# Reordering the first five tiles of a hybrid decoder layer, with identity matmuls in TensorE's first waits

**Profile.** How to read it: one execution, slowest core, us unless ns; L and a number is a source line. 1 busy time by engine, 2 the same in 40 slices (tenths; PEclk the granted TensorE clock), 3 DMA queues, 4 the chain that set the end, 5 groups by cost and what they waited for, 6 DMA issues and landing times.

```text
span 543.0 us, 13493 instructions; the slowest of 8 cores (539.3 to 543.0 us)
## 1 busy us (share of the span) xinstructions
PE 511.0 (94%) x5092; PEld 343.4 (63%) x5092; DVE 282.0 (52%) x578; ACT 292.2 (54%) x567; POOL 257.8 (47%) x268
## 2 busy tenths in 40 slices
PE   2879969998999999999999999999999999999995
PEld 1368535878545757676675857676674857676572
DVE  3645365534133436656474745646474745646453
ACT  2563534564531464656556564656556564756471
POOL 5490533254562453625455363635446363535441
PEclk9989998999999999999999999999999999999998
DMA  8999997982153222333323222333322223313001
GB/s 165 207 162 187 170 172 145 170 147 97 39 136 112 104 54 67 97 61 108 59 89 63 68 57 71 97 61 108 59 88 44 86 59 70 98 21 102 7 40 40
DMA packets 42081, 51.39 MB, mean 95 GB/s; under 512 B 31201, under 2 KB 31329, under 8 KB 42018
## 3 DMA queue, kind: packets, MB, share of 16 engines
q1 hardware_dynamic: 36416, 31.61, 21.5%
q0 software_dynamic: 4896, 18.38, 20.0%
q10 hardware_dynamic: 706, 0.54, 0.5%
HBM read 51.73 MB, written 8.39 MB: 111 GB/s over the span
## 4 chain that ended last, share of the span: by engine, by line
PE 88%; DVE 3%; ACT 3%; issue 2%; POOL 2%; ACTq 1%; DVEq 0%; POOLq 0%
PE pb L388 31%; PE pb L377 28%; PE po L489 19%; PE pb L434 2%; PE pb L464 1%; PE po L450 1%; PE po L453 1%; PE pb L423 1%; PE pb L521 1%; DVE t L973 1%; POOL edk L1140 1%; PE pb L501 1%; PE pb L409 1%; PE pb L505 1%; DVE St L905 1%
## 5 line engine op out<-in xcount | busy, mean ns | idle before, releaser
L377 PE MATMUL pb<-wi_bg,hT 128*128 128x512 bf16 x256 | 59.5, 387 | 4.3 <-DVE Qsb L963 4.3
L388 PE MATMUL pb<-hT,wi_ag 128*128 128x128 bf16 x1024 | 61.4, 222 | 0.0
L388 PEld LDWEIGHTS pb<-hT,wi_ag 128*128 128x128 bf16 x1024 | 59.9, 99 | 0.2
L388 PE MATMUL pb<-hT,wi_au 128*128 128x128 bf16 x1024 | 59.9, 219 | 0.0
L377 PE MATMUL pb<-wi_v,hT 128*128 128x512 bf16 x256 | 59.8, 385 | 0.0
L388 PEld LDWEIGHTS pb<-hT,wi_au 128*128 128x128 bf16 x1024 | 58.1, 98 | 1.2
L377 PE MATMUL pb<-wi_av,hT 128*128 128x512 bf16 x256 | 57.9, 379 | 0.0
L1177 POOL TENSOR_TENSOR xr<-xr,t 128x1024 f32<-128x1024 f32 x15 | 35.2, 2348 | 38.1 <-DVE t L973 38.1
L1140 POOL TENSOR_TENSOR edk<-cs 128x256 f32<-128x256 f32 (+1 forms) x44 | 41.1, 965 | 24.4 <-DVE cs L872 24.4
L1149 POOL TENSOR_SCALAR Sb<-St,EX 128x256 bf16<-128x256 f32 x64 | 29.8, 484 | 36.2 <-ACT EX L678 21.4
L1163 POOL TENSOR_TENSOR usg<-usg,t 128x1024 f32<-128x1024 f32 x13 | 30.7, 2361 | 33.2 <-DVE t L945 33.2
(11 more groups left out here) (191 smaller groups left out, 955.2 us busy)
## 6 DMA issues: line engine op xcount, KB each, us to landing
xr<-x SPq DMA_DIRECT2D x16, 512.0 KB, 4.4
out<-xr SPq DMA_DIRECT2D x15, 512.0 KB, 2.9
xn<-x SPq DMA_DIRECT2D x12, 512.0 KB, 5.3
wreg<-w_out POOLq DMA_DIRECT2D x2, 2048.0 KB, 21.6
wi_v<-w_in POOLq DMA_DIRECT2D x2, 1024.0 KB, 21.0
wi_bg<-w_in POOLq DMA_DIRECT2D x2, 1024.0 KB, 33.0
wi_av<-w_in POOLq DMA_DIRECT2D x2, 1024.0 KB, 36.8
wi_au<-w_in POOLq DMA_DIRECT2D x2, 1024.0 KB, 44.8
```

The source lines that it names most:

```text
L377: ins = te.matmul(pt[:, :], lhsT=hT[:, c, :], rhs=wi[what][:, c, :], start=(c == 0), stop=(c == 7))
L388: ins = te.matmul(pt[:, j * 128:(j + 1) * 128], lhsT=wi[what][:, c, j * 128:(j + 1) * 128], rhs=hT[:, c, :], start=(c == 0), stop=(c == 7))
```

**Old kernel.**

| Measured | Value |
|---|---|
| Time, median of 3 (lowest to highest) | 543.16 us (543.02 to 543.48) |
| The profiled execution: its own time, and the span of its slowest core | 544.03 us, 543.0 us |
| TensorE busy in the span | 511.0 us (94%) |
| TensorE busy, 200 to 543 us of the span | 335.8 of 343.0 us |
| Granted TensorE clock at 35 to 40, 80 to 90, 130 to 140 us (share of full) | 0.70, 0.83, 0.83 |
| First transpose of TensorE starts | 10.19 us |
| Each of the two matmul pairs that spread b_s | 2.07 us, at 11.1 and 13.5 us |
| Wait of one transpose of bo (L472) for VectorE | 1.0 us |
| Load of w_s, from issue (33.94 us) to landing | 20.3 us |

**Computes.**

```python
def hybrid_layer(x, ...):                 # x: (8, 2048, 1024), w_in: (1024, 6160)
    h = rmsnorm(x, pre_g)
    z = h @ w_in                          # a_u, a_v, a_gate 1024; b_q, b_k 512; b_v, b_gate 1024; b_lr 16
    # A: in chunks of 128 tokens, 8 groups of 128 channels
    a_out = gelu(a_u) * (tril(w_s) @ layernorm(gelu(a_v)) + b_s) * silu(a_gate)
    # B: gated linear attention, 4 heads, chunks of 64 tokens
    log_a = log_sigmoid(b_lr @ w_a2 + b_a2) / 16
    o = gla_chunked(b_q, b_k, b_v, log_a)             # S_t = diag(a_t) S_(t-1) + k_t v_t^T
    b_out = rmsnorm(o, b_norm_g) * silu(b_gate)
    return x + rmsnorm(concat(a_out, b_out) @ w_out, post_g)
```

**Patch.**

- TensorE: 16 matmuls of the identity by itself into `po` ahead of the first transposes, and 8, 6 and 10 further on. The two spreads of b_s go behind the transposes of tiles 2 and 3. The two constant parts leave the attention loop and stand around au of tile 0; each transpose of bo goes about one step later.
- ScalarE: the copies of the low-rank result of tile 3 and log_decay(2) go ahead of the decays of tile 0; the copies of b_s go behind v of tiles 0 and 1; the norm of v goes ahead of the SiLU of the tile before.
- DMA: b_s and w_a2 are issued by SyncE; the small parameters wait for bg0, w_s for bg1, x of tile 4 for ag1.
- GpSimd: the two maskings of w_s go into the attention loop. VectorE follows suit, with tile 4's norm one step later.

```diff
 # TensorE
+        def keep_running(n):
+            for i in range(n):
+                te.matmul(po[:, 0:128], lhsT=identb[:, :], rhs=identb[:, :], start=True, stop=True)
         te.wait_ge(s_ident, 1)
+        keep_running(16)
         transposed_h(0)
-        spread_b_s(0)
+        keep_running(8)
         low_rank(0)
-        spread_b_s(1)
         transposed_h(1)
...
         gate(0)
+        keep_running(6)
         low_rank(1)
+        keep_running(10)
         by_token("v0", 0)
...
         transposed_h(2)
+        spread_b_s(0)
         transposed_h(3)
+        spread_b_s(1)
         low_rank(2)
...
         for t in range(G):
             by_token("bg0", t)
+            if t > 1:
+                transposed_bo(t - 2)
             by_token("bg1", t)
-            if t in (1, 2):
-                constant_part(t - 1)
             attend(t)
-            if t > 0:
-                transposed_bo(t - 1)
         by_token("av0", 0)
+        transposed_bo(G - 2)
         by_token("av1", 0)
+        constant_part(0)
         by_feature("au0", 0)
         transposed_bo(G - 1)
+        constant_part(1)
         by_feature("au1", 0)
 # ScalarE
         copy_v(0, 1)
+        copy_b_s(0)
+        copy_b_s(1)
         copy_lr(2)
+        copy_lr(3)
+        log_decay(2)
         decays_q(0)
+        copy_v(0, 2)
         decays_k(0)
-        copy_v(0, 2)
-        log_decay(2)
-        copy_lr(3)
+        log_decay(3)
         copy_v(0, 3)
-        log_decay(3)
...
+            filled(se, "sp1", t - 1)
+            norm_v(t)
             silu_a(t - 1)
-            norm_v(t)
 # SyncE
         load_xn(0)
+        sy.dma_start(out=bsr, in_=b_s[:, :]).then_inc(ld_bs, 16)
...
-        sy.wait_ge(ld_w["k"], 16)
+        sy.wait_ge(ld_w["bg0"], 16)
         sy.dma_start(out=bng[:, :], in_=bn_g[:, :]).then_inc(ld_bng, 16)
...
+        sy.wait_ge(ld_w["bg1"], 16)
         sy.dma_start(out=flat(wTf), in_=w_s[:, :]).then_inc(ld_wT, 16)
         sy.wait_ge(s_Q, 2)
+        sy.wait_ge(ld_w["ag1"], 16)
         load_xn(G)
 # GpSimd
-        ge.wait_ge(ld_wT, 16)
-        ge.tensor_tensor(out=wTb[:, :, :], in0=wTf[:, :, :], in1=tril, op=ALU.mult)
-        ge.tensor_tensor(out=wTf[:, :, :], in0=wTf[:, :, :], in1=tril, op=ALU.mult).then_inc(s_wTf, 1)
         scaled_state(0)
         for t in range(G):
             if t + 1 < G:
                 scaled_state(t + 1)
             root_o(t)
+            if t == 1:
+                ge.wait_ge(ld_wT, 16)
+                ge.tensor_tensor(out=wTb[:, :, :], in0=wTf[:, :, :], in1=tril, op=ALU.mult)
+            if t == 2:
+                ge.tensor_tensor(out=wTf[:, :, :], in0=wTf[:, :, :], in1=tril, op=ALU.mult).then_inc(s_wTf, 1)
```

More of the change, by code:

```diff
@@ L56, in list_of_uses @@
     uses = []
-    uses += [("hT", 0), ("Bs", 0), ("lr", 0), ("Bs", 1), ("hT", 1), ("gl", 0), ("lr", 1), ("v0", 0), ("gl", 1), ("v0", 1)]
-    uses += [("hT", 2), ("hT", 3), ("lr", 2), ("v0", 2), ("gl", 2), ("lr", 3), ("v0", 3), ("gl", 3)]
+    uses += [("hT", 0), ("lr", 0), ("hT", 1), ("gl", 0), ("lr", 1), ("v0", 0), ("gl", 1), ("v0", 1)]
+    uses += [("hT", 2), ("Bs", 0), ("hT", 3), ("Bs", 1), ("lr", 2), ("v0", 2), ("gl", 2), ("lr", 3), ("v0", 3), ("gl", 3)]
     uses += [("q", 0), ("q", 1), ("q", 2), ("q", 3), ("k", 0), ("k", 1), ("kdT", 0), ("sc", 0), ("k", 2), ("v1", 0), ("kdT", 1), ("sc", 1),
@@ L61, in list_of_uses @@
     for t in range(G):
-        uses += [("bg0", t), ("bg1", t)]
-        uses += [("Q", t - 1)] if t in (1, 2) else []
+        uses += [("bg0", t)] + ([("boT", t - 2)] if t > 1 else []) + [("bg1", t)]
         uses += [("o0", t), ("o1", t)] if t in (0, 2) else []
         uses += [("kv0", t), ("kv1", t)]
-        uses += [("boT", t - 1)] if t else []
-    uses += [("av0", 0), ("av1", 0), ("au0", 0), ("boT", G - 1), ("au1", 0)]
+    uses += [("av0", 0), ("boT", G - 2), ("av1", 0), ("Q", 0), ("au0", 0), ("boT", G - 1), ("Q", 1), ("au1", 0)]
     for t in range(1, G):
         uses += [("av0", t), ("av1", t), ("au0", t), ("au1", t), ("sp0", t - 1), ("sp1", t - 1), ("ag0", t - 1), ("ag1", t - 1)]
-        uses += [("hT", G)] if t == 1 else []
+        uses += [("hT", G)] if t == 2 else []
     uses += [("lr", G), ("sp0", G - 1), ("sp1", G - 1), ("ag0", G - 1), ("ag1", G - 1), ("gl", G), ("v0", G)]
@@ L309, in sp_program @@
         load_xn(0)
-        sy.wait_ge(ld_w["k"], 16)
+        sy.dma_start(out=bsr, in_=b_s[:, :]).then_inc(ld_bs, 16)
+        sy.wait_ge(s_fill, FILL["wa2f"])
+        for g in range(4):
+            sy.dma_start(out=wa2f[32 * g:32 * g + 16, :], in_=w_a2[:, :]).then_inc(ld_wa2, 16)
+        sy.wait_ge(ld_w["bg0"], 16)
         sy.dma_start(out=bng[:, :], in_=bn_g[:, :]).then_inc(ld_bng, 16)
@@ L578, in pe_program @@
             by_feature("ag1", t - 1)
-            if t == 1:
+            if t == 2:
                 transposed_h(G)
@@ L747, in act_program @@
         se.dma_start(out=nba2[:, :], in_=b_a2[:, :]).then_inc(ld_ba2, 16)
[L748 to L751, removed]
         se.wait_ge(s_konst, 2)
@@ L755, in act_program @@
         square_x(1)
-        copy_b_s(0)
         copy_lr(0)
-        copy_b_s(1)
         se.wait_ge(s_nba2, 1)
@@ L793, in act_program @@
         gelu_v(0)
-        square_x(G)
         gelu_u(0)
@@ L799, in act_program @@
             gelu_u(t)
+            filled(se, "sp1", t - 1)
+            norm_v(t)
             silu_a(t - 1)
-            norm_v(t)
+            if t == 1:
+                square_x(G)
         copy_lr(G)
@@ L1011, in dve_program @@
         take_q(1)
+        take_k(0)
         take_q(2)
-        take_k(0)
         take_q(3)
@@ L1020, in dve_program @@
         ve.wait_ge(ld_bng, 16)
-        ve.wait_ge(ld_lnb, 16)
-        ve.wait_ge(s_Bs, 2)
         for t in range(G):
             update_state(t)
-            if t in (1, 2):
-                add_constant_part(t - 1)
             mean_o(t)
@@ L1030, in dve_program @@
             normed_o(t)
+        ve.wait_ge(ld_lnb, 16)
+        ve.wait_ge(s_Bs, 2)
+        add_constant_part(0)
         take_boT(G - 1)
+        add_constant_part(1)
         stats_v(0)
-        mean_x(G)
         ve.wait_ge(ld_lng, 16)
         for t in range(1, G):
-            if t == 1:
+            stats_v(t)
+            if t == 2:
+                mean_x(G)
+            gate_sum(t - 1, 0)
+            if t == 2:
                 scale_x(G)
-            stats_v(t)
-            gate_sum(t - 1, 0)
-            if t == 1:
                 take_hT(G)
@@ L1203, in pool_program @@
         load_weights(("av1", "au0"))
+        ge.wait_ge(s_Bs, 2)
         decay_differences(1)
@@ L1221, in pool_program @@
         root_v(0)
-        root_x(G)
         for t in range(1, G):
             root_v(t)
+            if t == 2:
+                root_x(G)
             gated_u(t - 1)
```

**Predicted.** In the first 140 us TensorE's waits and the lower clock after some stretch the time; later TensorE is nearly always busy. Waits of 9.6 and 1.0 us plus 4.7 of clock give 15.3, less 3 to 4: 12 gained, 531 us, range 526.5 to 537.

**Effect.** New time over old: 0.9881, so faster.

The changed kernel takes 536.8 us (536.4 to 537.92) against 543.32 us, a ratio of 0.9881 (95% interval 0.9865 to 0.9896): 6.5 us faster, where 12 were forecast. The time lies inside the range, close to its upper edge. Run again later, beside the last experiment, it took 537.02 us against 544.77 us, a ratio of 0.9857 (0.9837 to 0.9877).

The account below looks back on a forecast made before the run.

Parts of the forecast that it names:

- This step, forecast at 1.9 + 1.6 = 3.5 us: Last spatial matmuls: 1.9 us wait for the norm of v goes; last ag takes 3.74 instead of 5.36 us, saving 1.6.
- The wait of gate 3 and the slow q: Start: gate 3's 3.4 us wait for ScalarE's low-rank copy goes, and q regains 1.4 us lost to the lower clock.
- The identity matmuls, which I had counted as nothing: Start: they quicken the first projections, but tiles 2 and 3 still arrive by DMA, so nothing was counted.
- The spread of b_s ahead of tile 2's low rank, named as a cost: Start: b_s matmuls now stand just ahead of low_rank 2; part of the 3 to 4 us taken off.
- The other cost named: q's earlier start meets GpSimd decay differences that hardly move; part of the 3 to 4 us taken off.
- The attention stage, forecast at 4.3 + 1.0 us of waits and 1.7 us of slow matmuls: bg of tiles 2 and 3: 4.3 us bank waits go; later bo transposes free 1.0; tile 3's bg regains 1.7.
- The strongest way to end slower: w_s, loaded only after bg1, stalls GpSimd and attention by 15 us, weights then late: 546 us; chance of slower 0.04.

Follow-up runs that it names:

- the last experiment: The changed kernel without the matmuls of the identity by itself and with another bank for the first av half: 534.73 us, ratio 0.9821.

**Why the forecast had the direction right and twice the size.**

**Main cause of the gain.** The kernel became 6.5 us faster because TensorE reaches the first output matmul earlier, at 130.43 instead of 137.55 us in the mean of the cores. About half of the gain is one move: ScalarE now norms v ahead of the SiLU of the tile before. With that order alone put back the kernel took 540.37 us, 3.6 us more than the changed kernel's 536.8 and 3.5 more than a kernel that keeps the new order on the same chip. The trace showed the price: the last spatial matmuls wait 1.88 us on every core, and on six of eight the ag matmuls behind them take 5.36 instead of 3.74 us. This step, forecast at 1.9 + 1.6 = 3.5 us, was right in kind, and in size for the slowest core; in the trace of the kernel before only three cores had the slow ag, so the mean over its cores is 2.5 us. Nearly all of the rest came in the attention stage, 3.9 us in the mean of the cores, where the constant part no longer holds banks. That part is read from the traces; no run put it back alone.

**The wait of gate 3 and the slow q, forecast at 3.4 + 1.4 = 4.8 us: the step that failed.** The wait for the copy of the low-rank result is gone, and q takes 7.31 instead of 8.93 us. But q starts at 33.55 us in the mean of the cores, as before (33.49), and the attention stage starts only 0.7 us earlier, about what the slow q had cost in the mean (0.9 us: it was slow on four of eight cores). I took the end of a wait for an earlier start. Gate 3 itself came 0.4 us earlier on the slowest core, as the clock now fell ahead of it: v of tile 2 took 3.36 us instead of 1.90, v of tile 3 behind it 1.90. In the mean of the cores the wait had been 2.5 us (3.4 on four cores, 1.5 to 2.0 on the others). Against it low_rank of tile 2 now starts 0.65 us later (26.95 against 26.30), and from there to q the matmuls take about 1.9 us longer (6.60 us, against 7.19 with the wait of 2.5 in it).

**The identity matmuls, which I had counted as nothing.** They make the first v fast (1.89 us on the slowest core, against 3.10 in the kernel before and 3.57 without them). The Trainium skill's page "TensorE: Matmul & The Clock Gate", section "What's actually happening", says that "the default state is throttled, and activity releases the throttle"; by these durations the traces agree, while the granted clock that the profile gives from 15 to 20 us, 1.00 in both kernels, doesn't show it. Yet the work that follows needs tile 2's x from DMA, so TensorE stands still sooner, 0.7 to 2.1 us ahead of tile 2's transposes, and the clock falls: between 25 and 30 us its mean is 0.50 on six of eight cores, 0.56 and 0.68 on the others. Without them TensorE stands still there for 0.6 us at most, the clock from 25 to 30 us is 1.00 on all eight cores, low_rank of tile 2 starts at the same 26.9 us, and q starts 1.0 to 1.1 us earlier than in kernels with them on the same chip (31.41 against 32.42 and 32.52). That kernel took 536.11 us: the identity matmuls brought nothing.

**The spread of b_s ahead of tile 2's low rank, named as a cost.** It was not what mattered: with the spreads ahead of tile 2's transposes q started at 32.47 us, as in the kernels beside it (32.42 and 32.52), and the kernel took 536.83 us. The other cost named, decay differences on GpSimd that hold an earlier q, hardly showed: without the identity matmuls, with q earliest, the stretch from q to bg took 24.4 us against 24.2.

**The attention stage, forecast at 4.3 + 1.0 us of waits and 1.7 us of slow matmuls: a little more than half of it came.** The constant part no longer holds banks, and those waits are gone. From the start of bg to the first output the mean falls from 79.15 to 72.72 us, 6.4 us, of which 2.5 are the norm of v; about 3.9 of the 7.0 are left. What came in their place: two waits of 0.53 us for the state, and a wait of 1.77 us of the first av half, whose bank held the attention output of tile 2 until VectorE had normed it, followed on two of eight cores by av at half the clock (3.52 instead of 1.89 us on the slowest). With another bank for that half alone both were gone, and the kernel took 534.59 us. Before the change that half had the same bank and no wait; it came 7.2 us later. I had read which buffer each old wait was for, but not who would still hold the bank of the next user once that user came earlier.

**What would have limited next.** Without the identity matmuls and with the other bank the kernel took 534.73 us, 2.3 us under the changed kernel on the same chip, though q started 2.0 and av 3.7 us earlier: TensorE then waited 0.95 to 2.12 us on every core for tile 4, whose x is loaded only once the last weights of the A branch (ag1) have landed. So part of the forecast 12 us seems to have been out of reach under the change's own order of loads; no run moved that load.

**The strongest way to end slower, a stall of GpSimd on the late w_s,** did not come. Its load was issued at 52.4 us and landed 15.1 us later, at 67.5; the masking that needs it began at 73.8 us.

**What to carry to other kernels.**

A wait that is removed is a gain only if what stands behind it in the list also starts earlier: compare the start of the next stage, not the waits. Filler matmuls that warm TensorE ahead of a DMA-bound wait can leave the clock lower where it matters; look at the granted clock of the stretch behind that wait. When uses are reordered in a rotating set of banks, look up who holds the bank that the first user of the next stage gets, and until when.

**What the runs showed of the hardware.**

In the five profiled executions that start with the identity matmuls the clock from 25 to 30 us was below full on 35 of 40 cores; in the three without them (the kernel before among them) on none of 24. A wait of the same length doesn't always lower it: in the second run of the changed kernel the first av half waited 1.77 us on all eight cores, and then took 3.40 to 3.54 us on three of them and 1.89 us on five. In both runs of the changed kernel the slowest core was one of those with the slow av half (3.52 and 3.54 us), and the slowest core sets the time.
